# A two-layer diffusion backbone with expert lookups on one core: the context's second layer moved between latent blocks, and a shorter first step

## What was changed

The first step computes only the four w_ada pieces that the first input step needs, and loads all of w_in ahead. The other 20 pieces of both layers are computed in the context's first attend-and-route step, which carries no experts: GpSimd issues their loads into two buffers, TensorE multiplies them in four column groups, ScalarE copies, TensorE sums the four, VectorE adds the bias. The second modulation step is gone; the cached context keys and values are loaded and expanded in each layer's input step 1. The context's second layer runs between latent blocks 2 and 3 of the first layer; its ids, gates and x2 wait in DRAM and are brought back later. In some steps three pieces of the next w_in are loaded ahead. Input steps of the second layer carry 3, 3, 2 and 2 heads. A block's sum can be ended at the start of a step and another's at its end.

```diff
 SHARES = {
     8: (9, (8, 28, 34, 40), (16, 18, 18, 18, 24)),
+    7: (9, (8, 28, 34, 40), (16, 18, 18, 18, 24)),
+    6: (8, (12, 32, 38, 44), (18, 20, 20, 20, 22)),
     4: (7, (14, 36, 44, 52), (20, 24, 24, 24, 20)),
-    5: (5, (16, 32, 36, 44), (28, 28, 28, 28, 28)),
 }
+CONTEXT_SHARES = (5, (16, 32, 36, 44), (28, 28, 28, 28, 28))
...
         def bias_rows_begin(pool):
-            pool.wait_ge(pieces_used, 8)
+            pool.wait_ge(pieces_used, 4)
...
+        def step_start():
...
+                    for c in range(IN_ADA):       # 4 pieces, one buffer each
+                        sp.dma_start(ada[:, c, :, :]..., a["w_ada"][0, c, :, :]).then_inc(piece_in[c], 16)
...
+                    for c in (4, 0, 1, 2, 3):
+                        if c < IN_ADA:
+                            sp.wait_ge(pieces_used, c + 1)
+                        i = IN_PLACES.index(c)
+                        sp.dma_start(w_in[i]..., a[f"w_in{i}"][0, :, :]).then_inc(w_in_ahead[i], 16)
...
+        LATER_ADA = [(0, c) for c in range(IN_ADA, ADA_PIECES)] + [(1, c) for c in range(ADA_PIECES)]
+        later = W[:, 2 * WP:4 * WP].rearrange("p (r k n) -> p r k n", r=2, k=KD)
...
+        def later_gpsimd(pool):
...
+                        if n >= 2:
+                            pool.wait_ge(ada_used, n - 1)
+                        pool.dma_start(later[:, n % 2, :, :]..., a["w_ada"][l, c, :, :]).then_inc(ada_in[n % 2], 16)
...
+        def later_tensor(pe):
+            def product(n):
+                pe.wait_ge(ada_in[n % 2], 32 * (n // 2 + 1))
+                if n >= 1:
+                    pe.wait_ge(ada_sb, n)
+                for k in range(KD):
+                    j = k % 4
+                    last = pe.matmul(bank(4)[32 * j:32 * j + 32, :], cond32[:, k, :], later[:, n % 2, k, :], start=(k < 4), stop=(k >= 4),
+                                     tile_position=(0, 32 * j))
+                last.then_inc(ada_used, 1)
...
     def step_attend_route(L, b, context, next_in, E, keep=False):
+            first = L == 0 and context
...
                         rows(i * HEAD_SHARE)      # TensorE's loop over 12 heads
+                        ada()
                         pe.wait_ge(exp_done, i + 1)
...
+                    if next_in is not None:
+                        for n, i in enumerate(AHEAD):
+                            if n < 2:
+                                sp.wait_ge(q_done, Q_PIECES - 1 + n)
+                            sp.dma_start(w_in[i]..., a[f"w_in{i}"][next_in, :, :]).then_inc(w_in_ahead[i], 16)
+                    if keep:
+                        sp.wait_ge(x2_done, 1)
+                        sp.dma_start(kept_x2_dram, ob[:, :]).then_inc(kept_out, 16)
...
-        step_modulation(0, None, first=True)
-        step_input(0, 0, True, True, None)
-        step_attend_route(0, 0, True, True, None)
-        for L in range(DEPTH):
-            step_input(L, 1, False, True, Experts(L, 0, 0, 1, begin=True, landings=landings))
-            for b in range(2, NBLK):
-                step_input(L, b, False, False, Experts(L, 0, b - 1, 1, landings=landings))
-            step_attend_route(L, 1, False, True, Experts(L, 0, NLAT, PH - NLAT, slots=DEEP, landings=landings))
-            step_attend_route(L, 2, False, False, Experts(L, 1, 0, PH, begin=True, ended=0, slots=DEEP, landings=landings))
-            for b in range(2, LAST):
-                step_attend_route(L, b + 1, False, False, Experts(L, b, 0, PH, begin=True, ended=b - 1, slots=DEEP, landings=landings))
-            if L + 1 < DEPTH:
-                step_modulation(L + 1, Experts(L, LAST, 0, 2, begin=True, ended=LAST - 1, landings=landings))
-                step_input(L + 1, 0, True, True, Experts(L, LAST, 2, 1, landings=landings))
-                step_attend_route(L + 1, 0, True, True, Experts(L, LAST, 3, PH - 3, end=True, slots=DEEP, landings=landings))
-            else: ...
+        step_start()
+        step_input(0, 0, True, True, range(IN_PIECES), None)
+        step_attend_route(0, 0, True, 0, None)
+        step_input(0, 1, False, True, AHEAD, Experts(0, 0, 0, 1, begin=True, landings=landings))
+        for b in range(2, NBLK):
+            step_input(0, b, False, False, (), Experts(0, 0, b - 1, 1, landings=landings))
+        step_attend_route(0, 1, False, None, Experts(0, 0, NLAT, PH - NLAT, slots=DEEP, landings=landings))
+        step_attend_route(0, 2, False, 1, Experts(0, 1, 0, PH, begin=True, ended=0, end=True, slots=DEEP, landings=landings))
+        step_input(1, 0, True, True, AHEAD, Experts(0, 2, 0, 1, begin=True, landings=landings))
+        step_attend_route(1, 0, True, None, Experts(0, 2, 1, 3, slots=DEEP, landings=landings), keep=True)
+        step_attend_route(0, 3, False, None, Experts(0, 2, 4, 4, slots=DEEP, landings=landings))
+        step_attend_route(0, 4, False, 1, Experts(0, 3, 0, PH, begin=True, ended=2, end=True, slots=DEEP, landings=landings))
+        step_input(1, 1, False, True, AHEAD, Experts(0, 4, 0, 3, begin=True, landings=landings))
+        step_input(1, 2, False, False, (), Experts(0, 4, 3, 3, landings=landings), restore=True)
+        step_input(1, 3, False, False, (), Experts(0, 4, 6, 2, end=True, landings=landings))
+        step_input(1, 4, False, False, (), Experts(1, 0, 0, 2, begin=True, kept=True, landings=landings))
+        step_attend_route(1, 1, False, None, Experts(1, 0, 2, 6, slots=DEEP, landings=landings))
+        step_attend_route(1, 2, False, None, Experts(1, 1, 0, PH, begin=True, ended=0, slots=DEEP, landings=landings))
+        step_attend_route(1, 3, False, None, Experts(1, 2, 0, PH, begin=True, ended=1, slots=DEEP, landings=landings))
+        step_attend_route(1, 4, False, None, Experts(1, 3, 0, PH, begin=True, ended=2, slots=DEEP, landings=landings))
```

More of the change, by code:

```diff
@@ L90, with __init__ @@
 class Experts:
-    def __init__(self, layer, block, first, heads, begin=False, end=False, ended=None, slots=RING, landings=None):
+    def __init__(self, layer, block, first, heads, begin=False, end=False, ended=None, slots=RING, landings=None, kept=False):
         self.layer, self.block, self.first, self.heads = layer, block, first, heads
         self.begin, self.end, self.ended = begin, end, ended
+        self.turn = int(ended is not None)
+        self.kept = kept
         self.order = row_order(heads)
@@ L222, in build @@
         ropeA = part(6 * HD)
+        ckvT_c = part(P)
         z = big[:, 0:IN_COLS]
@@ L294, in build @@
         cond_done = sem("cond_done")
+        cond_zero = sem("cond_zero")
         modT_done = sem("modT_done")
+        ada_in = [sem(f"ada_in{i}") for i in range(2)]
+        ada_used = sem("ada_used")
+        ada_sb = sem("ada_sb")
+        ada_sum = sem("ada_sum")
+        ada_row = sem("ada_row")
+        ada_T = sem("ada_T")
+        row_out = [sem(f"row_out{i}") for i in range(2)]
         kv_ctx = sem("kv_ctx")
@@ L362, in build @@
         bias_stored = es.enter_context(nc.semaphore("bias_stored"))
+        w_in_ahead = [es.enter_context(nc.semaphore(f"w_in_ahead{i}")) for i in range(IN_PIECES)]
         gath = [es.enter_context(nc.semaphore(f"gathered{i}")) for i in range(DEEP)]
@@ L619, in finish @@
                     dve.wait_ge(used_pe, E.by_pe[-1])
-                    last_sum(dve, [ring[:, i, :] for i in range(4)])
+                    last_sum(dve, [ring[:, i, :] for i in range(4)], E.turn)
             return rows, finish
@@ new lines, in build, with stored_of, wait_rows_stored @@
+        LATER_ADA = [(0, c) for c in range(IN_ADA, ADA_PIECES)] + [(1, c) for c in range(ADA_PIECES)]
+        later = W[:, 2 * WP:4 * WP].rearrange("p (r k n) -> p r k n", r=2, k=KD)
+        later_b = acc[0:2, :].rearrange("p (r n) -> p r n", r=2)
+        later_m = ring[0:2, RING - 1, :].rearrange("p (r n) -> p r n", r=2)
+        later_sb = diag[:, :, :].rearrange("p r n -> p (r n)")
+        def stored_of(n):
+            return not (LATER_ADA[n][0] == 1 and LATER_ADA[n][1] < IN_ADA)
+        def wait_rows_stored(eng, n, turns=(0, 1)):
+            for t in turns:
+                count = sum(1 for i in range(n) if i % 2 == t and stored_of(i))
+                if count:
+                    eng.wait_ge(row_out[t], 16 * count)
@@ new lines, in later_gpsimd, with row_to_dram, step @@
+        def later_gpsimd(pool):
+            at = [0]
+            def row_to_dram(n):
+                l, c = LATER_ADA[n]
+                pool.wait_ge(ada_row, n + 1)
+                if stored_of(n):
+                    pool.dma_start(mod_dram[l, :, :, :].rearrange("s m n -> s (m n)")[:, c * PIECE:(c + 1) * PIECE],
+                                   later_m[:, n % 2, :]).then_inc(row_out[n % 2], 16)
+            def step(count=1):
+                for _ in range(count):
+                    n = at[0]
+                    if n < len(LATER_ADA):
+                        l, c = LATER_ADA[n]
+                        if n >= 2:
+                            pool.wait_ge(ada_used, n - 1)
```

(138 more changed lines are left out.)

231 lines of the change are left out of this document (160 added, 71 removed).

## The program it belongs to

```python
sh1, sc1, g1, sh2, sc2, g2 = modulation(cond, w_ada, b_ada)      # (silu(cond) @ w_ada + b_ada), 6 rows of 1024
outs, state = token_mixer(x * (1 + sc1) + sh1, p)                # w_in (1024 x 2208), four groups of four heads
x = layer_norm(ALPHA * x + g1 * merge_groups(outs, ...), ...)    # w_out
x = layer_norm(ALPHA * x + g2 * peer_ffn(x * (1 + sc2) + sh2, p), ...)

def peer_ffn(h, p):      # 8 heads, per token and head the top 16 of 16384 experts
    ...                  # eid, gate by two top-16 over sub-key scores
    act = gelu(einsum('thkd,td->thk', p['peer_u'][eid], xb))
    return einsum('thk,thkd->td', gate * act, p['peer_v'][eid])
```

## Baseline

| | |
|---|---|
| time, median of three | 4991.21 us |
| profiled execution, its own time | 5015.05 us |
| its span | 5013.1 us |
| mean granted TensorE clock | 0.775 |
| TensorE busy | 2958.2 us (59%) |
| VectorE busy | 3491.5 us (70%) |
| ScalarE busy | 630.6 us (13%) |
| GpSimd busy | 2870.0 us (57%) |
| moved by DMA | 1676.99 MB, mean 335 GB/s |
| software queue (the gathers), share of 16 engines | 71.0% |
| SyncE's queue, share of 16 engines | 16.3% |

### Its profile

How to read it: one execution, slowest core, us unless ns; L and a number is a source line. 1 busy time by engine, 2 the same in 40 slices (tenths; PEclk the granted TensorE clock), 3 DMA queues, 4 the chain that set the end, 5 groups by cost and what they waited for, 6 DMA issues and landing times. The chain is left out here.

```text
span 5013.1 us, 34961 instructions
## 1 busy us (share of the span) xinstructions
PE 2958.2 (59%) x9560; PEld 1554.6 (31%) x9560; DVE 3491.5 (70%) x7207; ACT 630.6 (13%) x1581; POOL 2870.0 (57%) x2857
## 2 busy tenths in 40 slices
PE   7648765465365555657564677645644653654454
PEld 1433343233133222412332334333322331332111
DVE  1265567787787967863578555687797787878775
ACT  0100120120120111100110012112101201211000
POOL 1226655476577557654664565536665765765775
PEclk8778877688688778878777886777787876877677
DMA  8457698799899899989897878869998998998998
GB/s 333 168 206 257 237 344 332 295 387 393 310 408 383 316 381 389 367 338 366 336 374 259 309 249 322 301 219 411 388 349 351 392 380 318 409 389 292 390 403 329
DMA packets 431201, 1676.99 MB, mean 335 GB/s; under 512 B 52160, under 2 KB 60416, under 8 KB 418928
## 3 DMA queue, kind: packets, MB, share of 16 engines
q0 software_dynamic: 370528, 1353.39, 71.0%
q1 hardware_dynamic: 60480, 321.37, 16.3%
HBM read 1653.47 MB, written 27.39 MB: 335 GB/s over the span
## 5 line engine op out<-in xcount | busy, mean ns | idle before, releaser
L569 PE MATMUL ps<-ring,diag 128*128 128x512 f32 x1456 | 852.0, 729 | 753.0 <-ACT diag L543 651.2
L499 POOL DMA_INDIRECT ring<-in_peer_v,eid_s x728 | 753.0, 1034 | 577.3 <-PE ps L569 318.0
L499 POOL DMA_INDIRECT ring<-in_peer_u,eid_s x728 | 800.5, 1100 | 331.8 <-issue 165.3
L601 DVE CUSTOM_DVE_ANT_0 ring<-ring,ps 128x1024 f32<-128x1024 f32 x552 | 665.4, 1217 | 273.7 <-DMA ring<-in_peer_u,eid_s 269.4
L569 PE MATMUL ps<-W,diag 128*128 128x512 f32 x1104 | 604.9, 684 | 301.6 <-DMA W<-in_peer_v,eid_s 199.7
L601 DVE CUSTOM_DVE_ANT_0 W<-W,ps 128x1024 f32<-128x1024 f32 x552 | 661.8, 1216 | 99.3 <-DMA W<-in_peer_u,eid_s 95.5
L499 POOL DMA_INDIRECT W<-in_peer_v,eid_s x552 | 555.2, 1006 | 255.9 <-issue 131.8
L499 POOL DMA_INDIRECT W<-in_peer_u,eid_s x552 | 578.3, 1048 | 214.9 <-issue 126.4
L569 PEld LDWEIGHTS ps<-ring,diag 128*128 128x128 f32 x1456 | 316.1, 231 | 1175.4 <-issue 1009.9
L611 DVE SCALAR_TENSOR_TENSOR acc<-ring,wsel,acc 128x1024 f32<-128x1024 f32 x364 | 474.6, 1304 | 86.2 <-DMA ring<-in_peer_v,eid_s 53.7
L569 PEld LDWEIGHTS ps<-W,diag 128*128 128x128 f32 x1104 | 218.0, 212 | 593.0 <-issue 319.3
(11 more groups left out here) (223 smaller groups left out, 3267.6 us busy)
## 6 DMA issues: line engine op xcount, KB each, us to landing
W<-in_w_q SPq DMA_DIRECT2D x40, 2048.0 KB
W<-in_w_ada SPq DMA_DIRECT2D x24, 2048.0 KB
W<-in_w_out SPq DMA_DIRECT2D x10, 4096.0 KB, 29.9
W<-in_w_in SPq DMA_DIRECT2D x16, 2048.0 KB, 11.5
ring<-in_peer_u,eid_s POOLq DMA_INDIRECT x728, 9.1
ring<-in_peer_v,eid_s POOLq DMA_INDIRECT x728, 7.1
toep<-mod_rows SPq DMA_DIRECT2D x20, 512.0 KB, 8.9
aux<-mod_rows SPq DMA_DIRECT2D x19, 512.0 KB, 13.8
```

The lines of the kernel that those rows point to most:

```text
L499: pool.indirect_dma_start(slot(E, r), None, a["peer_u"] if kind == "u" else a["peer_v"], bass.IndirectOffsetOnAxis(ap=eid_s[:, h % 4, k:k ...
L569: last = pe.matmul(acc_ps[:, c * 512:(c + 1) * 512], diag[:, (E.by_pe[r] - 1) % DIAGS, :], slot(E, r)[:, c * 512:(c + 1) * 512], start=Fal ...
L601: dve.tensor_tensor_reduce(out=slot(E, r), in0=slot(E, r), in1=x2, scale=1.0, scalar=0.0, op0=ALU.mult, op1=ALU.add, accum_out=dots[:, h % ...
```

## Expected

The prediction took the DMA engines to set the pace mid-kernel, but not in the opening. Removing the second modulation step (net minus 112 us) and the other terms summed to minus 84 to minus 88: 4,905 us, range 4,840 to 4,965.

## On the chip

Slower: a run takes 2.4% more time than it did.

| | before | after |
|---|---|---|
| time, median of four | 4990.93 us | 5119.35 us |
| ratio after to before | | 1.0235, 95% interval 1.0212 to 1.0257 |
| profiled execution, its own time / span | 5015.05 / 5013.1 us | 5119.54 / 5117.8 us |
| GpSimd busy | 2870.0 us | 2948.9 us |
| VectorE busy | 3491.5 us | 3493.1 us |

The kernel is 2.35% slower, 128 us by the medians. The work and the bytes are nearly the same; what grew is the length of stages.

What follows compares the result with a forecast made beforehand.

Steps and rivals of the forecast that it cites:

- moving the heads: Two heads of the removed second modulation step go elsewhere, plus 78 us; fuller second-layer input steps use idle DMA time, minus 25.
- the 20 later w_ada pieces: First attention step: 40 MB through two buffers, twelve pieces pacing the head loop at 90 us instead of 37; plus 65 us.
- The price of a moved head: Mid-kernel attention steps with eight heads: one head of 16.8 MB added or taken costs about 38 to 42 us.
- The short first step: Opening: four of 12 modulation pieces, used by about 38 us, bias rows then hold GpSimd to about 83; minus 33 us.
- A block's end inside a step: Two more block sums end inside a step, where nothing hides them: about 18 us each, plus 36 us.
- The weights loaded ahead: Three input weight pieces are loaded ahead: minus 15 us.
- The way to slower that the prediction named: Serialised pieces lengthen the first attention step by 130 us, 8-slot input steps pay 50 per added head: about 5,010 us; slower 0.07.
- the minus 25: Second-layer input steps carry 10 heads instead of 4 and fill DMA time left idle at share 0.79: minus 25 us.

## Looking back

### Why the prediction was wrong

4,905 us was forecast, 4,840 to 4,965, and 5,119 us measured; before took 4,991 us. Two terms of the sum failed: moving the heads was put at plus 53 us and cost about 170, and the 20 later w_ada pieces were put at plus 65 us and cost 125. One run took back each of them. Several smaller terms held or nearly held.

**The main cause is in two nearly equal parts: expert heads moved into input steps, and w_ada pieces woven into the first attention step.** With the context's second layer put back behind the last latent block, and so one head again in each input step, the kernel took 4,988 us; that order also spares the detour of the context's ids, gates and x2 through DRAM and one block end. With the 20 later w_ada pieces left out of the first attention step, and the new order kept, it took 4,991 us. Each is about 130 us below the changed kernel's 5,119 us, and both stand just under the kernel before on their chip (0.9976 and 0.9973). Taking back either one brings the kernel to the time of before.

**The price of a moved head failed.** The prediction took 38 to 42 us a head from the attention steps of eight heads, 420 us. It put the two heads of the second modulation step elsewhere at plus 78 us, and took 25 us off because input steps would fill idle DMA time, since the stage of four input steps and one attend had a DMA share of only 0.79. The price did not follow from its rows either: those 420 us at 371 GB/s are 156 MB and not 148, and 16.8 MB at that rate take 45 us. What a head costs depends on the step and on how many it has:

- Input step: 52 us with none, 72 with one, 122 to 126 with two (a block's end taken off), 173 with three. The first costs 20 us, every further one about 50.
- Context's attention step: 151 us with none, 236 with three, 313 with five and a block's end of about 20: 28 us a head.
- Latent attention step: 285 to 303 us with four, 348 with six, 421 to 423 with eight: 22 to 37 us a head.

The change took heads from attention steps, where four given up returned 124 us and two returned 58 us (some 30 us each, block ends left out), gave two to a latent attend for 45 us, and gave six to input steps, where they cost 308 us, 51 us each. Together that is about 170 us in place of 53, and with the smaller terms it used up the 185 us of the second modulation step. The average share of 0.79 was no idle time to be filled: an input step with one head was at 0.73, with three at 0.83, and it grew by 102 us.

**Why 50.** At the 410 GB/s that the fullest slices of the page show, the 16.8 MB of a head would take 41 us; this is an estimate of what a head costs in a step that the transfers fill. In the second 3-head input step, of 173 us, GpSimd's issue was slower than that: its 96 gather instructions took 115 us and the 0.3 us gaps between them 26 us, together 47 us a head, and its other instructions 13 us; it waited 7 us for a slot of the ring (the buffers that gathered rows land in). The length of a gather goes with what VectorE runs beside it. In the changed kernel a gather instruction that began during a product with x2 in PSUM took 0.94 us (mean of 690), one that began during a product with both operands in SBUF, which is what input steps run, 1.49 us (mean of 139), and one that began during a scaled sum of v rows, also with two inputs in SBUF and found in every step with experts, 1.43 us (mean of 427). With the products of the input steps cut to a quarter of their width, a gather that began during one took 0.98 us (mean of 42); the gathers of that step took 13 us less and the step 158 us in place of 173, and the kernel took 5,015 us; that also spares VectorE work, so the 16 us are not GpSimd's beyond doubt. The Trainium skill, "SBUF — State Buffer", section "Who interferes with whom", says that a VectorE instruction with two SBUF inputs contends with a GpSimd instruction that reads SBUF; the trace agrees for gathers, whose row numbers are in SBUF, 1.49 against 0.94 us. The section infers that a tensor_tensor leaves the writing of descriptors alone; for the products and sums here the measurement decides otherwise. A ring of 8 instead of 16 slots cost an attention step of eight heads 60 us. In the second 3-head input step the ring was not what held it, but in the first, of 190 us, GpSimd waited 26 us for slots. No run gave an input step 16 slots, so how the 50 us divide between issue, transfers and ring is not settled.

**"The 20 pieces cost the first attention step 65 us" was half of it.** It went from 151 to 276 us, and 153 us without the pieces. The prediction costed each piece as a transfer of 7 to 8 us, though the twelve in about 110 us that it named beside that are 9 us each. Twelve pieces were to pace the loop over the heads at 90 us instead of 37; the loop took 126 us, against 36 without pieces. The eight behind it were to cost 12 us; they cost 33. What the term left out is what a piece costs the engines that carry the step besides its transfer: with small loads and no bias loads behind the second piece the loop still took 83 us. Loads of an eighth of the size gave back 21 us, so the transfers alone were not the price; a bias row loaded for two pieces only gave back 25 us, and both together 56 us. In program order TensorE's product waits for the later of piece and bias row; the bias row is only issued once the row of two pieces earlier has gone through TensorE, ScalarE, TensorE and VectorE to GpSimd; and the attention's own matmuls wait behind that product. What remains, 67 us, goes with TensorE's own work on the pieces, 56 us of busy time even in that run and 75 in the changed kernel; outside its busy time TensorE spent 76 us of the step without pieces, 87 us with both loads cut and 124 us in the changed kernel. No run took away that work alone, so this part is argued and not shown. A DMA share of 0.37 showed that the DMA engines had room, not that the loop had.

**What held.** The short first step gave 47 us (33 forecast); its bias rows were built in 24 us and not in the 43 us of before. A block's end inside a step cost 19 us in the second latent attend, 423 to 442 us (18 forecast). The weights loaded ahead came with 7 us less in the first latent input step of layer 1, 89 to 82 us, and with 7 us less in that of layer 2 in the run with the old order (15 forecast for all), but the context's input step of layer 2 grew from 72 to 78 us. The way to slower that the prediction named had both prices right: an attention step longer by 130 us (125 measured) and 50 us for each added head (51), though it put the 50 down to the 8 slots, which in the second 3-head step were only 7 us of waiting. Its time, 5,010 us, was too low: with these two prices in the prediction's own sum, in place of the 65 and the minus 25, it comes to some 5,045 to 5,070 us, since six heads at 8 to 12 us more than assumed are 48 to 72 us. Another 28 us lie in the attention steps, which returned 132 us for a net four heads and not 160. Its chance, 0.07, was too small. The trace of before had no input step with more than one head and no attention step with pieces, so it could not show either price; it did show, step by step, that a head in an attention step was worth 28 to 34 us and not 38 to 42.

### What to carry to other kernels

Price a unit of work that is moved between stages by the difference that one more or one less makes in each stage, taken from stages of the same kind with different loads, not by the average or the idle share of one of them: here the same head was worth 20 us, 22 to 37 or 50. A stage that waits on hand-overs between engines has idle engines, but a stream that is woven in program order into that chain can lengthen it by its own waits, and it seems by its own work too: here 20 pieces of 2 MB made a step of 153 us one of 276. What a way to run them without stopping the engines of the chain would give was not tried. And when two loads arrive in parallel, shortening either alone shows little: test them together before acquitting both.

### What the runs showed of the hardware that was not expected

- GpSimd's gather instruction was stretched by VectorE's SBUF-to-SBUF products from 0.94 to 1.99 us at worst. That interval is the issue, not the move: the Trainium skill, "Perfetto Trace Analysis", section "DMA Instruction — SWDGE (GPSIMD)", says that it ends with the descriptors, and the trace agrees, with landings a median 6.3 to 7.3 us after the issue.
- The pieces' matmuls (128x512) had a median of 1,060 ns in the changed kernel, where TensorE waited 73 us for the bias rows, and 593 ns with both loads cut, where it waited 25 us for the two loads; the step's granted clock was 0.73 and 0.80. Of the 320 records of these matmuls 212 began at the lower of the two levels, 1.2 and 2.4 GHz, in the changed kernel, and 88 with both loads cut; the median was 1,061 ns at the lower level and 592 ns at the higher in both. So waits may cost twice, once themselves and once in the matmuls behind them; that the waits brought the lower level about was not shown.
